# Routing's norm transposed, drained and multiplied in halves of 256 tokens, and the normed tokens stored before a weight load

### What does this kernel compute?

```python
x = x + g1 * (concatenate([ssd_x, attn_x], axis=-1) @ w_out)
h2 = rms_norm(x, norm2) * (1 + sc2) + sh2           # "norm2_2" in the kernel
moe = hier_moe(h2, w_group, b_group, w_expert, b_expert, w_gate, w_up, w_down)
x = x + g2 * moe
return rms_norm(x, norm_final)

# hier_moe, in words:
# logits = h2 @ [w_group | w_expert] + biases       (4 + 32 columns)
# best group by its logit, top two experts inside it, softmax weights of both
# y[token] = sum over its two experts of weight * (silu(h @ w_gate) * (h @ w_up)) @ w_down
```

### What does the change do?

The norm ahead of routing joins those that are transposed in halves: each half takes four banks, which hold two rows of 256 tokens each. TensorE transposes tiles 0 and 1 into the first four banks and tiles 2 and 3 into the next four. ScalarE drains rows 0, 1, 4, 5 and VectorE rows 2, 3, 6, 7 of each half; VectorE drains the first half before it norms tile 3, ScalarE after its last root. The logits are sixteen products of 256 tokens instead of eight of 512, into the first bank of the first half (`LOGITS`) instead of bank 0. The unread filler products of this norm (11 before the first tile, 7 before the last transpose) are no longer issued. On the sync engine the store of the normed tokens is issued before expert 2's up weights, not after them.

```diff
--- before.py
+++ after.py
@@ -374,7 +374,7 @@
 
         SPLIT_NORMS = ("norm1", "mix1", "norm2", "norm1_2", "mix2")
         SPLIT = 256
-        IN_HALVES = SPLIT_NORMS[1:]
+        IN_HALVES = (*SPLIT_NORMS[1:], "norm2_2")
 
         def rows_of_norm(s):
 
@@ -382,7 +382,7 @@
 
         def by_act(k):
 
-            return k[-1] // 2 % 2 == 0 if k[0] == "context" else k[-1] % 2 == 0
+            return k[-1] // 2 % 2 == 0 if k[0] in ("context", "norm2_2") else k[-1] % 2 == 0
 
         hT_act = steps("hT_by_act", [k for s in NORMS for k in rows_of_norm(s) if by_act(k) or s in SPLIT_NORMS])
         hT_dve = steps("hT_by_dve", [k for s in NORMS for k in rows_of_norm(s) if not by_act(k) or s in SPLIT_NORMS])
@@ -569,7 +569,7 @@
 
         def plan_half(s, half, skip=0):
             for n in range(KT // 2):
-                banks.plan(("hT", s, half, n), (hT_dve, (s, half, 2 * n + 1)), 0 if n else skip)
+                banks.plan(("hT", s, half, n), (hT_step((s, half, 2 * n)), (s, half, 2 * n + 1)), 0 if n else skip)
 
         def plan_sides(name, steps_, s):
 
@@ -661,7 +661,9 @@
                 banks.plan(("yoff", i), (y_read, (i, "off")))
                 banks.plan(("ydiag", i), (y_read, (i, "diag")))
         plan_sides("out2", x3, "mix2")
-        plan_norm("norm2_2")
+        for half in range(2):
+            plan_half("norm2_2", half)
+        LOGITS = banks.at["hT", "norm2_2", 0, 0][1]
 
 
         def by_k(name):
@@ -958,12 +960,12 @@
 
             banks.filled(sp, ("out2", TT - 1, 1))
             load_expert(sp, 1, 1, None)
+            normed.wait(sp, ("norm2_2", TT - 1, 0))
+            normed_by_act.wait(sp, TT - 2)
+            sp.dma_start(h_d.rearrange("(t p) n -> p t n", p=P), xn[:, 0:TT, :]).then_inc(h_stored, 16)
             for half, landed in enumerate((first_in, second_in)):
                 sp.wait_ge(landed[1], 16)
                 load_rows(sp, 2, 0, 1, half, early_up[:, :])
-            normed.wait(sp, ("norm2_2", TT - 1, 0))
-            normed_by_act.wait(sp, TT - 2)
-            sp.dma_start(h_d.rearrange("(t p) n -> p t n", p=P), xn[:, 0:TT, :]).then_inc(h_stored, 16)
 
             route_pe.wait(sp, "halves")
             sp.wait_ge(h_stored, 16)
@@ -1456,11 +1458,17 @@
                 if t < TT - 1:
                     row_factor_2.wait(act, t)
                     normed_by_act.tick(s.activation(xn[:, t, :], x[:, t, :], ACT.Copy, scale=rstd[:, t:t + 1]), t)
-            norm_drains("norm2_2")
+            for half in range(2):
+                cols = slice(half * SPLIT, half * SPLIT + SPLIT)
+                for j in (0, 1, 4, 5):
+                    bank = banks.filled(act, ("hT", "norm2_2", half, j // 2))
+                    sc, sh = NORMS["norm2_2"][-1](j)
+                    hT_act.tick(s.activation(hT[:, j, cols], bank[:, j % 2 * SPLIT:j % 2 * SPLIT + SPLIT], ACT.Identity, scale=sc,
+                                             bias=sh), ("norm2_2", half, j))
 
             route_pe.wait(act, "halves")
             route.wait(act, "cleared")
-            route_act.tick(s.activation(lgT[0:36, :], ps[0][0:36, :], ACT.Copy), "even")
+            route_act.tick(s.activation(lgT[0:36, :], ps[LOGITS][0:36, :], ACT.Copy), "even")
             route.wait(act, "max")
             for t in range(TT):
                 last = s.activation(gexp[:, t, :], gl[:, t, 0:4], ACT.Exp, bias=g8[:, t, 0:1],
@@ -1534,7 +1542,10 @@
 
             def tile_transposed(name, t, opened):
 
-                normed.wait(pe, (name, t, NORMS[name][2][-1][0]))
+                if name == "norm2_2" and t < TT - 1:
+                    normed_by_act.wait(pe, t)
+                else:
+                    normed.wait(pe, (name, t, NORMS[name][2][-1][0]))
                 for j in range(KT):
                     at = j % 2 * SPLIT + t % 2 * P
                     last = tr(opened[j // 2][:, at:at + P], xn[:, t, :].rearrange("p (q j) -> p j q", j=KT)[:, j, :])
@@ -1950,14 +1961,16 @@
                                   dtx[:, i % 2, h * HD:(h + 1) * HD], True, True)
                     banks.close(last, ("ydiag", i))
             grow("w_out2", sides("out2"), two_rows, order=by_halves("mix2"), between={1: lambda: half_transposed("mix2", 1)})
-            norm("norm2_2")
-
+            half_transposed("norm2_2", 0)
+            half_transposed("norm2_2", 1)
+            for half in range(2):
+                cols = slice(half * SPLIT, half * SPLIT + SPLIT)
+                for j in range(KT):
+                    row, k = 64 * (j % 2), ("norm2_2", half, j | 1)
+                    hT_step(k).wait(pe, k)
+                    last = mm(ps[LOGITS][row:row + 36, cols], route_w[:, j, :], hT[:, j, cols], j < 2, j >= KT - 2)
             for steps_, step in banks.last:
                 steps_.wait(pe, step)
-            for j in range(KT):
-                row = 64 * (j % 2)
-                hT_row("norm2_2", j)
-                last = mm(ps[0][row:row + 36, :], route_w[:, j, :], hT[:, j, :], j < 2, j >= KT - 2)
             route_pe.tick(last, "halves")
             route_act.wait(pe, "even")
             route.wait(pe, "odd")
@@ -2578,8 +2591,18 @@
                     rooted.wait(dve, ("norm2_2", t - 1))
                     row_factor_2.tick(v.reciprocal(rstd[:, t - 1:t], roots[:, t - 1:t]), t - 1)
 
+            def half_drained_2(half):
+
+                cols = slice(half * SPLIT, half * SPLIT + SPLIT)
+                for j in (2, 3, 6, 7):
+                    bank = banks.filled(dve, ("hT", "norm2_2", half, j // 2))
+                    sc, sh = NORMS["norm2_2"][-1](j)
+                    hT_dve.tick(v.tensor_scalar(hT[:, j, cols], bank[:, j % 2 * SPLIT:j % 2 * SPLIT + SPLIT], sc, sh, ALU.mult,
+                                                ALU.add), ("norm2_2", half, j))
+
+            half_drained_2(0)
             norm_tiles("norm2_2", [TT - 1])
-            norm_drains("norm2_2")
+            half_drained_2(1)
             route.tick(v.memset(lgT, 0.0), "cleared")
 
             y_gate = gates[:, 0, 0:512]
@@ -2588,7 +2611,7 @@
 
             route_pe.wait(dve, "halves")
             route.wait(dve, "cleared")
-            route.tick(v.tensor_copy(lgT[64:100, :], ps[0][64:100, :]), "odd")
+            route.tick(v.tensor_copy(lgT[64:100, :], ps[LOGITS][64:100, :]), "odd")
             route_pe.wait(dve, "logits")
             link(v.tensor_tensor(lg[:, :, :], ps[1][:, 0:TT * 36].rearrange("p (t n) -> p t n", t=TT),
                                  route_bias[:, :].unsqueeze(1).broadcast_to([P, TT, 36]), ALU.add))
```

### Where does the old version spend its time?

The page is one execution under the profiler, slowest core; times in us unless marked ns, Lnnn a source line. Parts: engine busy times, 40 slices in busy tenths (PEclk is TensorE's granted clock), DMA queues, the critical chain, the costliest instruction groups (busy, mean ns, idle before and its releaser), DMA issues.

```text
span 1509.2 us, 20758 instructions
## 1 busy us (share of the span) xinstructions
PE 1446.4 (96%) x7948; PEld 996.6 (66%) x7948; DVE 890.6 (59%) x1604; ACT 540.6 (36%) x986; POOL 102.8 (7%) x134
## 2 busy tenths in 40 slices
PE   8999999999999999999998898989999999999996
PEld 7786668888888888887887777764434443444342
DVE  4856884567787667873675775553434443444435
ACT  5555774443443332252436784411111111111112
POOL 0001000000000000001004330010101010100000
PEclk9999999999999999999999999999999999999998
DMA  7213010355544358713012105468999999999994
GB/s 256 99 56 126 2 57 20 111 150 152 142 129 122 99 193 273 250 66 112 29 56 71 57 16 223 163 260 350 411 408 410 407 411 401 412 397 405 405 413 164
DMA packets 113739, 312.59 MB, mean 207 GB/s; under 512 B 14143, under 2 KB 65759, under 8 KB 92139
## 3 DMA queue, kind: packets, MB, share of 16 engines
q1 hardware_dynamic: 110131, 303.30, 54.2%
q0 software_dynamic: 3200, 7.87, 1.6%
q10 hardware_dynamic: 312, 0.10, 0.0%
HBM read 311.18 MB, written 4.25 MB: 209 GB/s over the span
## 4 chain that ended last, share of the span: by engine, by line
PE 87%; DVE 5%; ACT 3%; issue 2%; SPq 1%; DMA 1%; POOL 0%; DVEq 0%; ACTq 0%; POOLq 0%
PE bank L1519 79%; PE bank L1522 8%; SPq L943 1%; DVE hTc L2690 1%; ACT hT_high L1179 0%; DVE hT L2701 0%; ACT arena L1439 0%; DVE weights_low L2117 0%; ACT ring L1408 0%; ACT weights_high L1108 0%; DMA gains<-in_norm_g 0%; DVE ring L2499 0%; DMA xn<-normed_tokens,token_index 0%; DVE arena L2548 0%; ACT ring L1418 0%
## 5 line engine op out<-in xcount | busy, mean ns | idle before, releaser
L1519 PE MATMUL bank<-weights_high,hT_high 128*128 128x512 f32 (+2 forms) x672 | 235.1, 384 | 5.7 <-DVE hT_low L2163 3.8
L1519 PE MATMUL bank<-weights_low,hT_high 128*128 128x512 f32 (+2 forms) x528 | 199.4, 378 | 0.0
L2117 DVE TENSOR_TENSOR weights_low<-ring,weights_high 128x2048 fp32r<-128x2048 f32 (+2 forms) x59 | 131.0, 2221 | 107.9 <-ACT weights_high L1108 107.1
L1519 PE MATMUL bank<-hT_high,weights_high 128*128 128x512 f32 (+1 forms) x448 | 170.0, 379 | 1.5 <-DVE hT_low L2163 1.5
L1519 PE MATMUL bank<-hT_high,weights_low 128*128 128x512 f32 (+1 forms) x448 | 167.6, 374 | 0.0
L1519 PE MATMUL bank<-hT_low,weights_high 128*128 128x512 f32 (+1 forms) x448 | 167.6, 374 | 0.0
L1108 ACT ACTIVATE weights_high<-ring 128x2048 fp32r<-128x2048 f32 (+2 forms) x59 | 109.4, 1855 | 156.6 <-PE bank L1519 146.8
L1519 PEld LDWEIGHTS bank<-weights_high,hT_high 128*128 128x128 f32 x672 | 126.7, 189 | 29.9 <-issue 6.7
L2690 DVE TENSOR_TENSOR hTc<-bank,mod_gain 128x512 f32<-128x512 f32 x32 | 22.1, 691 | 184.4 <-PE bank L1522 184.4
L1519 PE MATMUL bank<-ring,hTc 128*64 128x512 f32 (+1 forms) x544 | 120.8, 583 | 0.0
L1519 PEld LDWEIGHTS bank<-weights_low,hT_high 128*128 128x128 f32 x528 | 99.8, 189 | 17.9 <-issue 0.2
(11 more groups left out here) (356 smaller groups left out, 2401.1 us busy)
## 6 DMA issues: line engine op xcount, KB each, us to landing
arena<-in_w_down SPq DMA_DIRECT2D x16, 2048.0 KB, 15.0
ring<-in_w_gate SPq DMA_DIRECT2D x32, 1024.0 KB, 12.5
ring<-in_w_up SPq DMA_DIRECT2D x32, 1024.0 KB, 14.7
ring<-in_w_down SPq DMA_DIRECT2D x16, 2048.0 KB, 15.4
arena<-in_w_gate SPq DMA_DIRECT2D x30, 1024.0 KB, 13.7
arena<-in_w_up SPq DMA_DIRECT2D x30, 1024.0 KB, 16.0
xn<-in_w_ada SPq DMA_DIRECT2D x48, 512.0 KB, 4.8
ring<-in_w_up SPq DMA_DIRECT2D x44, 512.0 KB, 5.3
```

Of the source, the lines that this page charges most:

```text
L1519: return nc.tensor.matmul(o, lhsT, rhs, start=start, stop=stop)
L2117: low_ready.tick(v.tensor_tensor(part_view(w_low, key), raw_view(key), part_view(w_high, key), ALU.subtract), k)
```

### What were the times without the change?

| | before |
|---|---|
| median of 3 runs | 1510.74 us (1508.83 to 1511.6) |
| profiled execution | 1510.98 us, its span 1509.2 us |
| PE busy | 1446.4 us, 96% of the span |
| PE weight load busy | 996.6 us, 66% |
| VectorE (DVE) busy | 890.6 us, 59% |
| ScalarE (ACT) busy | 540.6 us, 36% |
| GpSimd (POOL) busy | 102.8 us, 7% |
| chain that ended last, by engine | PE 87%, DVE 5%, ACT 3%, issue 2% |
| DMA | 312.59 MB, mean 207 GB/s |

### Did it help?

About level: a run takes 0.15% less time than it did.

| | before | after |
|---|---|---|
| median | 1510.45 us (1508.06 to 1512.78, 14 runs) | 1508.63 us (1505.75 to 1510.27, 14 runs) |
| ratio to before | | 0.9985, 95% interval 0.9979 to 0.9992 |
| profiled execution, its span | 1510.98 us, 1509.2 us | 1507.37 us, 1505.5 us |

The change makes the kernel 0.15% faster, by the ratio's interval 1.2 to 3.2 us. A second measurement of it gave 1507.76 us against 1511.02, ratio 0.9982 (0.9974 to 0.9991).

A forecast was written before the change was run, and what follows sets the result against it. The prediction took the routing chain, with PE waiting, to set expert 0's start and everything after it. Logits about 3.1 us earlier, with a possible 0.3 hold, counted as 2.8 to 2.9, gave 1507.8 us, range 1505.4 to 1510.6.

The forecast's parts named there:

- The path: Routing chain ahead of expert 0: its gain should reach the end, as each expert load waits for PE.
- The size of the step: First transposes to logits: logits end near 974.7 us, about 3.1 earlier; 2.8 to 2.9 counted after a possible hold.
- a small hold of the last norm: DVE's first four half drains sit ahead of the last reciprocal and may hold it by 0.3 us.
- The term that missed: Tile 3's transposes and the logits: transposes end near 971.0 us, two logit halves cost 3.6 together with no wait.
- a way to a loss of 2 us or more: Routing chain and behind: TensorE's clock falls without the 18 fillers, to about 1513 us; chance of slower 0.08.
- A smaller term: DVE's drains of the second half: half of 3.04, about 1.5 us, ending near 972.5 under the first logit half.
- the forecast's way to a loss by slow drains beside the memset: DVE's early drains slow beside GpSimd's memset, delaying the last norm: to about 1513 us; chance of slower 0.08.
- The store: Store of the normed tokens, ahead of expert 2's up weights: lands about 5 us earlier, near 990, not holding the gather.

### Why was the prediction right in size, and which of its steps missed?

The main cause of the outcome: the routing chain before expert 0 became shorter, since half of the tokens are transposed and drained before the last norm and the logits no longer wait for four drains of 512 tokens. In two traces of the changed kernel the logits end 9.0 us after the last residual addition, against 10.6 before, and expert 0's first transposes start at 35.0 and 35.1 us against 36.7. In two more traces TensorE's clock stayed full, and there the logits end at 7.5: one with unread filler products put into the norm's gaps, and one with TensorE's instructions unchanged and only two DMA issues moved (the store back to its old place, the gate load behind it held until expert 0's tokens were transposed). The kernel went from 1510.45 to 1508.63 us, ratio 0.9985 (0.9979 to 0.9992). The forecast was 1507.8 us, a step of 2.9 from the 1510.74 known then. The measured step was 1.8 us (1.2 to 3.2), and 3.3 (1.4 to 3.9) when the same two kernels were measured again. So the forecast's size lies within what was measured, but how close it came is in part luck, as its sum left out a term of about 1.6 us that both traces of the changed kernel show.

- **The path.** Forecast: what the routing path gains reaches the end, because each load in the expert loop waits for TensorE. As far as the change goes the medians agree: expert 0 starts 1.6 and 1.7 us earlier in the changed kernel's two traces, and its two medians are 1.8 and 3.3 us lower. That a larger gain would reach the end whole is not shown: in the two traces with full clock expert 0 starts 2.9 and 3.3 us earlier, and the medians of those kernels are 2.2 and 2.4 us lower. Single traces can't settle it. From expert 0's first transposes to the end of the span they took 505.3 us before, 505.4 and 505.8 with the change, and 508.0 and 507.2 in those two, mainly because stages of the expert loop with the same work come in two lengths. Two of them in the kernel before, 13.4 us at a granted clock of 1.00 and 15.0 us at 0.89:

```profile
1056.95:1070.34 13.39, 12.23 (x62) 4.88 (x61) 4.31 (x7) 1.61 (x3) 1.40 (x2) 1.00 1.02 411
1086.76:1101.75 14.99, 13.83 (x63) 5.19 (x61) 4.30 (x7) 1.61 (x3) 1.39 (x2) 0.89 1.02 411
```

  Such a stage more or less is worth as much as the whole change, and which stages are long differs between executions of one kernel: from expert 4 to expert 5 the changed kernel took 13.4 us in one trace and 15.1 in the other. The waits of TensorE in the expert loop after the change (releaser: us in total, times, longest) also hold a line that the kernel before doesn't have:

```profile
PE bank L1527 <- DMA arena<-in_w_up: 1.4, 2, 1.0
```

  It was 1.9 us in the changed kernel's second trace. But with the halves and the store in its old place, where expert 0 starts later than before (38.1 us), it was 1.4 us too, and in the two traces where expert 0 starts earliest 0.6 and 0.2. So the earlier start is not shown to be its cause, and how much of the gain it takes stays open.
- **The size of the step.** Forecast: 3.1 us off the chain, 2.8 to 2.9 after a small hold of the last norm. The hold was 0.2 us. The term that missed is the cost of tile 3's transposes and of the logit products, put at about 1.3 and 3.6 us, the full clock's price: in the changed kernel's own two traces they took 1.97 and 4.4, at half clock (1.2 GHz granted), after idle stretches of 0.8 and 1.3 us, in an order that no longer has fillers. So the chain's gain was 1.6 us there. With the clock full it was 3.15 (10.61 less 7.46), as forecast. That the missing fillers cause the half clock is not shown, as the clock also stayed full once without them. The forecast had named the falling clock only as a way to a loss of 2 us or more; it is a discount on the gain that some executions pay and others do not. With eight fillers put into those gaps the kernel took 1508.05 us, not distinguishable from 1508.63. A smaller term was off as well, without a price: VectorE's four drains of 256 tokens were put at half of those of 512, 1.5 us, and took 1.9. They took 1.9 both beside GpSimd's memset and without it, so the forecast's way to a loss by slow drains beside the memset did not come about.
- **The store.** Forecast: ahead of the up weights it lands near 990 us and so does not hold the gather. It landed by 988.6, 4.3 us earlier counted from the last addition (about 5 was said). With the store's move alone the kernel took 1510.67 us, ratio 0.9999: nothing. But with the halves alone and the store left where it was it took 1514.71 us, ratio 1.0036, slower than before. The forecast saw only one link between store and gather, the landing, and that one would have held even in the old place: there the store landed by 994.6 and the gather was issued at 998.1. The second link is the weight load behind the store. Expert 2's gate load is issued the moment the store lands; in the old place that is 3.4 us ahead of the now earlier gather, which then took 6.8 us to TensorE's transposes instead of 3.9. TensorE idled 4.0 us and came back at half clock, another 2.3 us. Holding that gate load until the first tokens were transposed, with the store still in its old place, brought 1508.64 us with the gather at 3.8 us. So the two parts of the change don't add: nothing and 4.5 us slower alone (1514.71 beside 1510.24 of the kernel before), 1.8 us faster together.

The Trainium skill, page "DMA: Bandwidth & Descriptors", section "Queues, rings and completion order", says that each DMA engine takes turns between the queues that have work for it, a packet at a time. By that rule a gather from GpSimd's queue shares the engines with the sync engine's loads and doesn't pass them. The traces agree: the gather took 6.8 us where the DMA engines stayed full for 4.4 us from its issue (share 0.98 to 0.99), 3.9 in the kernel before, where they stayed full for about 2 us (0.97), and 3.8 with no load beside it. On the clock, its page "TensorE: Matmul & The Clock Gate", Part 1, says that the gate runs free of the kernel, so the same kernel can differ from run to run. Here two traces of the changed kernel agree, as behind the first gather the granted clock fell to 0.57 in one and stayed at 1.00 in the other. So do the same TensorE instructions of the norm, with 0.83 over ten us in a trace of the changed kernel and 1.00 in the trace with the two DMA issues moved.

### What carries over to other kernels?

When a change makes a small transfer on the path start earlier, look at what large load now stands just ahead of it: the earlier start can put it into the traffic that it used to miss, and moving that load, earlier or later, is then part of the same change. Look also for a load that is released by the very event that the small transfer needs, as the gate load is by the store's landing here. Test the parts of a combined change both ways before judging them, since here one part alone was worth nothing and the other alone cost 0.36%. A saving read off a chain of TensorE steps with gaps between them should be priced at both granted clocks.

### What was not expected of the hardware?

- A gather of 64 rows of 4 KB (0.26 MB) was slowed by 2.9 us by a 2.1 MB load issued 3.4 us ahead of it, and by no more than 0.2 us by the same load issued 4.9 us ahead (3.9 us against 3.8 with the load issued later). The DMA issues from 993 to 1006 us, of before first and then of the halves alone, give the median of the gathers in that stretch:

```profile
xn<-in_w_gate SPq DMA_DIRECT2D x2, 1024.0 KB, 6.2
xn<-normed_tokens,token_index POOLq DMA_INDIRECT x2, 3.5
```

```profile
xn<-in_w_gate SPq DMA_DIRECT2D x2, 1024.0 KB, 7.3
xn<-normed_tokens,token_index POOLq DMA_INDIRECT x2, 5.8
```

- Half clock in a short stretch is not a property of the kernel alone. The same TensorE instructions with the same waits took 1.97 and 4.4 us in two executions of one kernel and 1.16 and 3.65 in a kernel that differs only in two DMA issues, and a second stretch of half clock, worth 1.6 us between expert 0 and expert 1 (11.4 against 9.8 us), was in one trace of the changed kernel and not in the other.
